# Expert weights in halves: 1 MB transfers, each awaited and given back by itself

## The diff under test

Each expert unit comes as two transfers of 1 MB, its columns 0 to 2047 and 2048 to 4095, which are the first and the second half of the contraction rows (four of the eight steps `c` of gate and up, two of the four of down). The order is: first halves of both experts, then second halves of both. A pair of halves has one semaphore for arrival and one for release. TensorE awaits the second halves in the middle of a product, and gives back the first halves at the matmul in its middle and the second halves at the first matmul behind it, which is now also one of the scatter or of the gather, as these go through `mm` too. The prefetch of the first six units waits for the same slots as before. Packets, one row of a partition each, become 8 KB instead of 16 KB.

```diff
--- before.py
+++ after.py
@@ -361,6 +361,8 @@
         x_in = [sem(f"x_in{j}") for j in range(4)]
         first_in = [sem(f"first_in{j}") for j in range(4)]
         slot_used = [sem(f"slot_used{i}") for i in range(RING)]
+        half_full = [[sem(f"half_full{i}_{h}") for h in range(2)] for i in range(RING // 2)]
+        half_used = [[sem(f"half_used{i}_{h}") for h in range(2)] for i in range(RING // 2)]
         bank_full = [sem(f"bank_full{i}") for i in range(ROT)]
         bank_read = [sem(f"bank_read{i}") for i in range(ROT)]
         s = {n: sem(n) for n in (
@@ -445,17 +447,21 @@
                     sp.wait_ge(slot_used[SLOT[u]], TURN[u])
                 sp.dma_start(ring[SLOT[u]][:, :], a["dense"][u]).then_inc(slot_full[SLOT[u]], 16)
 
-            def load_expert(n, unit):
-                i = EXPERT_SLOT[n]
-                sp.dma_start(ring[i][:, :], a["experts"][bass.ds(unit, 1)].rearrange("u p n -> (u p) n")).then_inc(
-                    slot_full[i], 16)
+            def load_half(n, h, unit):
+                part = slice(h * UNIT // 2, (h + 1) * UNIT // 2)
+                sp.dma_start(ring[EXPERT_SLOT[n]][:, part],
+                             a["experts"][bass.ds(unit, 1)].rearrange("u p n -> (u p) n")[:, part]).then_inc(half_full[n // 2][h], 16)
+
+            def early(i, h):
+                return int(i == 2 and h == 1)
 
             def expert_rest(done):
                 with sp.Fori(0, EXPERT_UNITS // RING - 1) as b:
-                    for n in range(RING):
-                        early = 2 if n >= RING - 2 else 1
-                        sp.wait_ge(slot_used[EXPERT_SLOT[n]], b + done + (DENSE_USES[EXPERT_SLOT[n]] + early))
-                        load_expert(n, b * RING + n + RING)
+                    for i in range(RING // 2):
+                        for h in range(2):
+                            sp.wait_ge(half_used[i][h], b + done + (1 + early(i, h)))
+                            for n in (2 * i, 2 * i + 1):
+                                load_half(n, h, b * RING + n + RING)
 
             for n in range(RING):
                 if EXPERT_SLOT[n] == PART_SLOT:
@@ -464,16 +470,18 @@
                     if EXPERT_SLOT[n] == FOUR_SLOT:
                         sp.wait_ge(s["chunk_used"], MIX0 + FG)
                     sp.wait_ge(slot_used[EXPERT_SLOT[n]], DENSE_USES[EXPERT_SLOT[n]])
-                load_expert(n, n)
+                for h in range(2):
+                    load_half(n, h, n)
             expert_rest(0)
             sp.wait_ge(s["route_ready"], 1)
             n_rounds = sp.value_load(rounds[0:1, 0:1], min_val=1, max_val=T // CAP)
             with sp.If(n_rounds > 1):
                 with sp.Fori(1, n_rounds) as r:
-                    for n in range(RING):
-                        early = 1 if n >= RING - 2 else 0
-                        sp.wait_ge(slot_used[EXPERT_SLOT[n]], r * (EXPERT_UNITS // RING) + (DENSE_USES[EXPERT_SLOT[n]] + early))
-                        load_expert(n, n)
+                    for i in range(RING // 2):
+                        for h in range(2):
+                            sp.wait_ge(half_used[i][h], r * (EXPERT_UNITS // RING) + early(i, h))
+                            for n in (2 * i, 2 * i + 1):
+                                load_half(n, h, n)
                     expert_rest(r * (EXPERT_UNITS // RING))
             sp.wait_ge(s["h_ready"], KD * 4)
             sp.dma_start(out, H).then_inc(s["out_done"], 16)
@@ -563,6 +571,7 @@
                     i.then_inc(left.pop(), 1)
                 elif inc is not None:
                     i.then_inc(inc, 1)
+                return i
 
             def gemm(name, tile, mtiles, ktiles, src, ready=None, cols=T, per=2, first_block=0, first_tile=0):
 
@@ -1032,8 +1041,8 @@
                     for m in range(2):
                         c = 2 * part + m
                         o = ps[:, 6 + (n0 + part) % 2, m * T:(m + 1) * T]
-                        pe.matmul(o, yp_hi[:, c * P:(c + 1) * P], SGt[:, par, :], start=True, stop=False)
-                        i = pe.matmul(o, yp_lo[:, c * P:(c + 1) * P], SGt[:, par, :], start=False, stop=True)
+                        mm(o, yp_hi[:, c * P:(c + 1) * P], SGt[:, par, :], True, False)
+                        i = mm(o, yp_lo[:, c * P:(c + 1) * P], SGt[:, par, :], False, True)
                     i.then_inc(s["sc_full"], 1)
 
             def gather(tp, half, first):
@@ -1042,8 +1051,7 @@
                     o = ps[:, first + c % 4 // 2, c % 2 * T:(c % 2 + 1) * T]
                     for tau in range(2):
                         for n, x in enumerate((t_hi, t_lo)):
-                            i = pe.matmul(o, x[:, tau, c * P:(c + 1) * P], S2[:, tp, tau, :], start=tau + n == 0,
-                                          stop=tau + n == 2)
+                            i = mm(o, x[:, tau, c * P:(c + 1) * P], S2[:, tp, tau, :], tau + n == 0, tau + n == 2)
                     if c % 2:
                         i.then_inc(s["gath_full"], 1)
 
@@ -1064,19 +1072,24 @@
                     for n in range(4):
                         pair, tp, par = turns * 4 + n, n // 2, n % 2
 
-                        def expert_weights(j):
-                            i = EXPERT_SLOT[j]
-                            pe.wait_ge(slot_full[i], turns * (16 * BODY // RING) + 16 * (DENSE_USES[i] - (i == 0) + n + 1))
-                            left.append(slot_used[EXPERT_SLOT[(j - 2) % RING]])
-                            return ring[i]
-
+                        def await_half(j, h):
+                            pe.wait_ge(half_full[j // 2][h], turns * 128 + 32 * (n + 1))
+
+                        def release_half(j, h):
+                            left.append(half_used[j // 2][h])
+
+                        release_half(4, 1)
                         for up in range(2):
                             if up:
                                 pe.wait_ge(s["yp_ready"], pair + 1)
                                 pe.wait_ge(s["ylo_ready"], pair + 1)
                                 scatter(turns * 20, 5 * n, 1 - par)
-                            w = expert_weights(2 * up), expert_weights(2 * up + 1)
+                            w = [ring[EXPERT_SLOT[2 * up + e]] for e in range(2)]
                             for c in range(KD):
+                                if c % 4 == 0:
+                                    await_half(2 * up, c // 4)
+                                    if c:
+                                        release_half(2 * up, 0)
                                 if par == 0 and up == 0:
                                     pe.wait_ge(s["xg_ready"], turns * 16 + (8 * tp + c + 1))
                                 for e in range(2):
@@ -1084,6 +1097,7 @@
                                     mm(ps[e * CAP:(e + 1) * CAP, up, :], xg[:, tp, c, lo:lo + CAP],
                                        w[e][:, c * FE:(c + 1) * FE], c == 0, c == KD - 1,
                                        s["gu_full"] if e == 1 and c == KD - 1 else None)
+                            release_half(2 * up, 1)
                         pe.wait_ge(s["sc_free"], turns * 20 + (5 * n + 5))
                         for tau in range(2):
                             i = pe.transpose(ps[:, 6 + (5 * n + 4) % 2, tau * P:(tau + 1) * P],
@@ -1096,8 +1110,12 @@
                             i = pe.transpose(ps[:, 0, c * P:(c + 1) * P], hs[:, c * P:(c + 1) * P], ident[:, :])
                         i.then_inc(s["ht_full"], 1)
                         pe.wait_ge(s["ht_ready"], pair + 1)
-                        w = expert_weights(4), expert_weights(5)
+                        w = [ring[EXPERT_SLOT[4 + e]] for e in range(2)]
                         for c in range(KE):
+                            if c % 2 == 0:
+                                await_half(4, c // 2)
+                                if c:
+                                    release_half(4, 0)
                             for half in range(2):
                                 for e in range(2):
                                     lo = c * D + half * 512
```

## What the kernel has to compute

```python
def second_block(x, ...):
    ...
    x = x + g2 * hier_moe(modulate(rmsnorm(x, norm2[layer]), sh2, sc2), ...)
    return rmsnorm(x, final_norm)

def hier_moe(h, w_rg, b_rg, w_re, b_re, w_eg, w_eu, w_ed):
    bsz, l, d = h.shape
    t = h.reshape(bsz * l, d)
    n_tok = t.shape[0]
    f32 = jnp.float32
    p_grp = jax.nn.softmax((t @ w_rg + b_rg).astype(f32), axis=-1)
    p_top_grp, grp = lax.top_k(p_grp, 1)
    logit_exp = jnp.einsum('td,gde->tge', t, w_re) + b_re
    sel = jnp.broadcast_to(grp[:, :, None], (n_tok, 1, EXPERTS_PER_GROUP))
    logit_sel = jnp.take_along_axis(logit_exp, sel, axis=1)[:, 0]
    p_exp = jax.nn.softmax(logit_sel.astype(f32), axis=-1)
    p_top, j_top = lax.top_k(p_exp, TOP_K_INNER)
    gate = p_top_grp * p_top / jnp.sum(p_top, axis=-1, keepdims=True)
    eid = grp * EXPERTS_PER_GROUP + j_top
    n_assign = n_tok * TOP_K_INNER
    e_flat = eid.reshape(-1)
    g_flat = gate.reshape(-1)
    tok_flat = jnp.repeat(jnp.arange(n_tok, dtype=jnp.int32), TOP_K_INNER)
    order = jnp.argsort(e_flat)
    e_s, tok_s, g_s = e_flat[order], tok_flat[order], g_flat[order]
    counts = jnp.bincount(e_flat, length=N_EXPERTS)
    padded = (counts + EXPERT_BLOCK - 1) // EXPERT_BLOCK * EXPERT_BLOCK
    start = jnp.cumsum(counts) - counts
    end_pad = jnp.cumsum(padded)
    start_pad = end_pad - padded
    dest = start_pad[e_s] + jnp.arange(n_assign, dtype=jnp.int32) - start[e_s]
    n_blocks = -(-(n_assign + N_EXPERTS * (EXPERT_BLOCK - 1)) // EXPERT_BLOCK)
    n_rows = n_blocks * EXPERT_BLOCK
    row_tok = jnp.full((n_rows,), n_tok, jnp.int32).at[dest].set(tok_s)
    row_gate = jnp.zeros((n_rows,), f32).at[dest].set(g_s)
    blk_exp = jnp.minimum(jnp.searchsorted(end_pad, jnp.arange(n_blocks) * EXPERT_BLOCK, side='right'),
                          N_EXPERTS - 1)
    t_pad = jnp.concatenate([t, jnp.zeros((1, d), t.dtype)], axis=0)
    rows = t_pad[row_tok].reshape(n_blocks, EXPERT_BLOCK, d)

    def expert_block(args):
        xb, e = args
        return (jax.nn.silu(xb @ w_eg[e]) * (xb @ w_eu[e])) @ w_ed[e]

    y_rows = lax.map(expert_block, (rows, blk_exp)).reshape(n_rows, d)
    y = jax.ops.segment_sum(y_rows.astype(f32) * row_gate[:, None], row_tok,
                            num_segments=n_tok + 1)[:n_tok]
    return y.astype(h.dtype).reshape(bsz, l, d)
```

## Baseline

| | before |
|---|---|
| time, median of 3 runs | 1614.36 us (1613.97 to 1614.97) |
| the profiled execution | 1613.49 us, its span 1611.7 us |
| PE busy | 1485.6 us, 92% |
| DVE busy, ACT busy | 761.4 us, 47%; 588.9 us, 37% |
| granted TensorE clock, mean | 0.976 |
| HBM read | 380.76 MB |
| expert transfers | 96 of 2048 KB, median 13.3 us from issue to landing |

### Profiler output for the unedited kernel

One profiled execution on the slowest core, in us unless ns is written; L12 is line 12 of the kernel. 1 busy time (PEld: TensorE's weight loads), 2 busy tenths in 40 slices (PEclk: granted clock), 3 DMA queues, 4 the chain that ended last, 5 costly groups with the idle time before them and its releaser, 6 DMA issues.

```text
span 1611.7 us, 22305 instructions
## 1 busy us (share of the span) xinstructions
PE 1485.6 (92%) x9328; PEld 1116.9 (69%) x9328; DVE 761.4 (47%) x1079; ACT 588.9 (37%) x847; POOL 81.1 (5%) x65
## 2 busy tenths in 40 slices
PE   7999999999999899999979998888989989999896
PEld 7889889999898689999834587576434434434343
DVE  5567756674575627764335454855212112122122
ACT  5543455444555645444442232653111111111112
POOL 2000000000031001000000000502000000000000
PEclk9999999999999899999999999898999999999997
DMA  9553464545645655454622220043899999999991
GB/s 378 216 189 125 167 247 169 203 165 203 255 163 187 240 193 217 168 199 173 268 90 83 76 105 1 1 163 151 351 427 427 429 429 429 429 429 428 429 428 78
DMA packets 27872, 382.98 MB, mean 238 GB/s; under 512 B 3168, under 2 KB 3296, under 8 KB 4496
## 3 DMA queue, kind: packets, MB, share of 16 engines
q1 hardware_dynamic: 27072, 377.71, 59.2%
q0 software_dynamic: 720, 4.11, 0.7%
HBM read 380.76 MB, written 1.05 MB: 237 GB/s over the span
## 4 chain that ended last, share of the span: by engine, by line
PE 43%; DMA 15%; DVE 5%; ACT 3%; issue 1%; SPq 0%; POOL 0%; ACTq 0%; DVEq 0%; POOLq 0%
PE ps L560 39%; DMA ring<-in_experts 14%; PE ps L1035 1%; DVE w_lo L1525 1%; DVE HM L1525 1%; PE ps L1036 1%; DVE SQ L1525 1%; PE ps L1045 1%; DVE work L1525 1%; ACT L1118 1%; ACT HM L1118 1%; DMA work<-in_ctx 1%; SPq L450 0%; ACT w_hi L1118 0%; ACT work L1118 0%
## 5 line engine op out<-in xcount | busy, mean ns | idle before, releaser
L1525 DVE TENSOR_TENSOR w_lo<-ring,w_hi 128x1024 fp32r<-128x1024 f32 x232 | 295.7, 1280 | 224.5 <-ACT w_hi L1118 224.5
L560 PE MATMUL ps<-ring,work 128*64 128x512 f32 x1536 | 341.7, 597 | 37.1 <-DMA ring<-in_experts 24.7
L560 PE MATMUL ps<-in_hi,w_hi 128*128 128x256 f32 x1152 | 328.6, 285 | 20.7 <-DVE w_lo L1525 15.5
L1118 ACT ACTIVATE w_hi<-ring 128x1024 fp32r<-128x1024 f32 x232 | 244.2, 1056 | 242.8 <-PE ps L560 225.6
L560 PE MATMUL ps<-in_hi,w_lo 128*128 128x256 f32 x1152 | 325.5, 283 | 0.0
L560 PE MATMUL ps<-in_lo,w_hi 128*128 128x256 f32 x1152 | 325.2, 282 | 0.0
L560 PEld LDWEIGHTS ps<-ring,work 128*64 128x64 f32 x1536 | 111.3, 137 | 244.4 <-issue 232.6
L560 PEld LDWEIGHTS ps<-in_hi,w_hi 128*128 128x128 f32 x1152 | 218.9, 190 | 26.6 <-issue 20.1
L560 PEld LDWEIGHTS ps<-in_lo,w_hi 128*128 128x128 f32 x1152 | 219.1, 190 | 0.1
L560 PEld LDWEIGHTS ps<-in_hi,w_lo 128*128 128x128 f32 x1152 | 219.0, 190 | 0.0
L1118 ACT ACTIVATE work<-ps 128x512 f32<-128x512 f32 (+1 forms) x82 | 45.5, 576 | 432.5 <-PE ps L560 242.1
(11 more groups left out here) (245 smaller groups left out, 1913.7 us busy)
## 6 DMA issues: line engine op xcount, KB each, us to landing
ring<-in_experts SPq DMA_DIRECT2D x96, 2048.0 KB, 13.3
ring<-in_dense SPq DMA_DIRECT2D x82, 2048.0 KB, 8.3
ring<-in_dense SPq DMA_DIRECT2D x4, 512.0 KB, 7.8
cst<-in_ret_cst POOLq DMA_DIRECT2D x1, 1280.0 KB, 13.3
X<-in_x SPq DMA_DIRECT2D x4, 256.0 KB, 6.7
cst<-in_ssd_cst POOLq DMA_DIRECT2D x1, 1024.0 KB, 5.2
work<-in_ctx POOLq DMA_DIRECT2D x1, 1024.0 KB, 8.9
out<-HM SPq DMA_DIRECT2D x1, 1024.0 KB, 3.8
```

The costliest lines, as they stand in the source:

```text
L560: i = pe.matmul(o, l, r, start=start, stop=stop)
L1118: x = act.activation(o, i, f, **kw)
L1525: i = dve.tensor_tensor(out=o, in0=x, in1=y, op=op)
```

## Forecast, written ahead of the run

The prediction took the expert stage to be bound by its weight stream. Start -6.3, tail -3.5 and rate +1.4 summed to -8.4 us, giving 1606.0 us, range 1602.5 to 1610.5.

## Measured

New time over old: 0.9982, so close to no change.

The changed kernel takes 1610.88 us (median of 20 runs, 1609.09 to 1612.69) against 1614.51 us of the kernel before in the same series. The ratio is 0.9982, 95% interval 0.9975 to 0.9988: faster by 2.9 us, with 1.9 to 4.0 us inside the interval (the two medians lie 3.6 us apart, which is inside it too). The forecast was 8.4 us, with 1610.5 us as the upper end of its range.

A forecast was written before the change was run, and what follows sets the result against it.

The forecast's parts named there:

- The bound: Expert stage: the weight stream sets the pace, 29.4 us for a pair's six units against 27.5 us of TensorE.
- The start: Start of the expert refill: first slot comes back in the middle of the first gate product, refill starts 6.3 us earlier.
- The tail: End of the expert stage: 24.0 us of work behind the second gate half instead of 27.5, removing 3.5 us.
- The rate: Expert weight stream: twice as many transfers and packets of 8 KB cost 0.3%, 1.4 us of 441.
- smaller packets and more closings: Expert weight stream, slower case: saturated rate falls 3%, stream grows by 13 us, time 1618 us; chance of slower 0.07.

## Afterwards

### Why the forecast of 8.4 us came out as 3

The main cause: 8 KB packets move the expert weights at 422 GB/s where 16 KB packets moved them at 428, with the DMA engines full in both, and this stretches the stream that sets the end by 7.0 us. The forecast had 1.4 us there. Two gains, of 6.2 and 3.9 us, came close to the forecast's 6.3 and 3.5; 6.2 + 3.9 - 7.0 leaves 3.1 us, against a measured ratio of 0.9982 (0.9975 to 0.9988), or 2.9 us.

**The bound: right.** The claim was that the weight stream and not TensorE sets the pace, 29.4 us a pair against 27.5. The DMA share is 1.01 from 1200 to 1500 us before and after, and the time followed each change of the rate: 6 GB/s less, from 8 KB packets alone in the kernel before, took 6 us more (ratio 1.0037, 1.002 to 1.0055), and 19 GB/s less, from packets of 4 KB, took 17 us more (1631.13 us, a single execution, against 1614.47).

**The start: right.** It was said that giving back the first halves in the middle of the gate product starts the refill 6.3 us earlier; the windows show 6.2. A variant of the change that keeps rows of 16 KB takes 0.9943 of the time before. With its slots given back late again, and nothing else changed, the stream started within 0.7 us of where it did in the kernel before, counted from the first gate matmul, and the time went to 0.9976, that is up by 5 us; the stage of its profiled execution grew by 4.7 us.

**The tail: right.** It was said that the last product chain would end 3.5 us sooner behind the stream. It was 6.7 us behind instead of 10.6, 3.9 us less. In two variants with rows of 16 KB it was 7.6 and 6.5 us, so the gain is 3.0 to 4.1 us. With arrival in halves alone, rows of 16 KB and no early release, the kernel took 1610.17 us against 1614.47.

**The rate: the step that failed.** The forecast took it from a stretch of the kernel before, at 20 to 40 us, where the queues moved 427 GB/s with twice as many tiny packets per byte, and booked 0.3%. That stretch had 748 packets, of which 129 under 512 bytes were closing packets and only 80 more were under 8 KB; the rest were mostly whole rows of 16 KB. So it measured closings, and the sentence that used it covered "packets of 8 KB" as well, for which no stretch stood. By data packets the stretch reads otherwise: its 619 for 8.53 MB are only 19% more for each MB than the 2615 for 42.84 MB in the middle of the expert stage, where the change brings 100% more. If the 0.3% is put down to them, doubling them costs an estimated 1.6%, and the measured step from 428 to 422 GB/s is 1.6%. That the two agree so well is in part luck, as one row of 16 KB more or less is already 0.2% of the bytes of these 20 us. The forecast did name smaller packets and more closings as what could lower the rate, by 3% and 13 us, but did not price the packets in its sum. The two were then pulled apart:

| what was changed in the kernel before | packets a transfer | closings | MB in 100 us |
|---|---|---|---|
| nothing | 128 of 16 KB | 96 x 16 | 42.84 |
| two transfers a unit, whole rows | 64 of 16 KB | 192 x 16 | 42.76 |
| rows in two pieces, one transfer | 256 of 8 KB | 96 x 16 | 42.17 |
| rows in four pieces, one transfer | 512 of 4 KB | 96 x 16 | 40.94 |
| the change itself | 128 of 8 KB | 192 x 16 | 42.17 |

Doubling the transfers cost nothing that can be seen (ratio 0.9998, 0.9988 to 1.0008). What costs is the data packet. A unit of 2 MB is 131 KB an engine, 4.895 us at 428.4 GB/s, 4.973 at 421.7, 5.122 at 409.4: 8 more packets add 78 ns, 24 more add 227 ns, in both cases 9.5 to 9.7 ns each, for packets of 8 KB and of 4 KB alike. Times 8 packets and 90 refilled units that is the 7.0 us of the longer stream.

The Trainium skill, page "DMA: Bandwidth & Descriptors", section "Why small descriptors are slow (HBM only)", gives a fixed overhead of about 3 cycles a packet inside the engine; at the 850 MHz that this page of the Trainium skill names under "Where 436 GB/s comes from" this would be an estimate of 3.5 ns. The runs agree that the cost is one per packet, and measure 9.5 ns for it; the measurement decides. The Trainium skill's page "DMA: Bandwidth & Descriptors", section "Anatomy of one DMA — SWDGE (gpsimd) path", calls the semaphore write at a transfer's end "essentially free", there for transfers issued from GpSimd. For the transfers issued from SyncE here, the run with twice as many of them agrees within 0.2%, with 42.76 MB in 100 us against 42.84.

**What the change could have given.** With the first halves of both experts in one slot and in one row of 16 KB, so that waits and releases stay by halves but packets and transfers are as many as in the kernel before, the rate was 428 GB/s and the time 1604.41 us against 1613.74 (ratio 0.9943, 0.9926 to 0.9960). That is 9.2 us (6.5 to 11.9) where the forecast without its term for the rate says 6.3 + 3.5 = 9.8, so no further cost of the change shows, though the interval leaves room for one of up to 3 us.

### What to carry to other kernels

When a stage is bound by a saturated DMA stream, split what is waited for and given back, but keep the contiguous run of a partition row as long as it was: rearrange the weights in HBM so that one transfer holds the halves that are needed together. For an added packet book its cost, here 9.5 ns of its engine, over the whole stream and not only near the change. This was seen with one core running and with rows of 16, 8 and 4 KB. When a rate is read off another stretch, count in it the very kind of packet that the change brings.

### What the runs showed of the hardware that was not expected

Each data packet costs about 9.5 ns of its engine beside its bytes, even when the queue is full: 428, 422 and 409 GB/s with rows of 16, 8 and 4 KB. The closing packets, 16 for each transfer, cost nothing that can be seen: 648 instead of 325 in 100 us left the rate at 428 GB/s. And the part behind the stage, from the end of the last down product to the end of the span, went with the granted clock of TensorE in it, though none of the changes touches it:

| kernel | us behind the stage | granted clock there |
|---|---|---|
| before | 24.8 | 0.65 |
| the change | 24.7 | 0.64 |
| the halves with rows of 16 KB | 24.0 | 0.70 |
| two transfers a unit | 23.4 | 0.75 |
| rows in two pieces | 23.0 | 0.76 |
| the halves with rows of 16 KB, slots given back late | 23.1 | 0.83 |
| rows in four pieces | 22.9 | 0.83 |

So up to 2 us between two single executions may come from behind the stage. Why the clock was granted differently there was not tested.
